# Two gated feed-forwards of a float32 network with seven block products in place of eight per weight unit

**Trace summary.** How to read it: one execution, slowest core, us unless ns; L and a number is a source line. 1 busy time by engine, 2 the same in 40 slices (tenths; PEclk the granted TensorE clock), 3 DMA queues, 4 the chain that set the end, 5 groups by cost and what they waited for, 6 DMA issues and landing times.

```text
span 2481.6 us, 35012 instructions
## 1 busy us (share of the span) xinstructions
PE 2462.3 (99%) x14580; PEld 2158.7 (87%) x14580; DVE 1340.7 (54%) x3165; ACT 550.7 (22%) x1084; POOL 167.0 (7%) x268
## 2 busy tenths in 40 slices
PE   9999999999999999999999999999999999999998
PEld 7879888987888898988898988897889889889888
DVE  6652774566268637598454579852625433325332
ACT  3451100144200022311041311023512111432101
POOL 2000110000031000011000121030000000000000
PEclk9999999999999999999999999999999999999999
DMA  7836885573389745588554488643244444335442
GB/s 224 225 101 199 292 292 200 147 191 107 121 304 316 239 149 150 205 307 297 174 155 135 139 303 303 239 149 103 89 149 153 153 144 145 123 115 167 152 148 77
DMA packets 403241, 457.95 MB, mean 185 GB/s; under 512 B 50751, under 2 KB 374776, under 8 KB 403084
## 3 DMA queue, kind: packets, MB, share of 16 engines
q1 hardware_dynamic: 370098, 340.53, 43.7%
q0 software_dynamic: 29936, 112.73, 12.5%
q10 hardware_dynamic: 3050, 2.46, 0.4%
HBM read 451.48 MB, written 1.29 MB: 182 GB/s over the span
## 4 chain that ended last, share of the span: by engine, by line
PE 92%; DVE 6%; issue 1%; ACT 0%; DMA 0%; ACTq 0%; DVEq 0%
PE job_bank L891 65%; PE job_bank L946 11%; PE mix_bank L946 4%; PE job_bank L1274 3%; DVE sb_arena L2534 3%; DVE sb_arena L2508 1%; PE mix_bank L1193 1%; PE mix_bank L1221 1%; PE job_bank L1249 1%; PE mix_bank L1235 1%; DVE sb_arena L2506 1%; PE mix_bank L1565 0%; PE mix_bank L922 0%; PE mix_bank L1340 0%; PE mix_bank L1520 0%
## 5 line engine op out<-in xcount | busy, mean ns | idle before, releaser
L891 PE MATMUL job_bank<-sb_h,sb_ring 128*128 128x256 f32 (+1 forms) x5920 | 1296.6, 380 | 0.1
L891 PEld LDWEIGHTS job_bank<-sb_h,sb_ring 128*128 128x128 f32 (+1 forms) x5920 | 1116.2, 190 | 164.1 <-issue 11.4
L891 PE MATMUL job_bank<-sb_arena,sb_ring 128*128 128x256 f32 x1840 | 400.3, 379 | 0.1
L891 PEld LDWEIGHTS job_bank<-sb_arena,sb_ring 128*128 128x128 f32 x1840 | 348.9, 190 | 49.8 <-issue 1.8
L2508 DVE SCALAR_TENSOR_TENSOR sb_arena<-sb_arena,sb_par 128x256 f32<-128x256 f32 x722 | 333.9, 502 | 13.3
L2534 DVE SCALAR_TENSOR_TENSOR sb_arena<-sb_arena,sb_c_act 128x256 f32<-128x256 f32 x672 | 325.9, 485 | 24.0
L1712 ACT ACTIVATE sb_arena<-job_bank 128x512 f32<-128x512 f32 x178 | 106.2, 597 | 1015.0 <-PE job_bank L891 951.5
L946 PE MATMUL job_bank<-sb_h,sb_ring 128*128 128x128 f32 x1600 | 184.1, 275 | 1.4 <-ACT sb_h L2004 1.4
L946 PEld LDWEIGHTS job_bank<-sb_h,sb_ring 128*128 128x128 f32 x1600 | 181.2, 192 | 1.8 <-issue 1.6
L832 POOL DMA_DIRECT2D sb_arena<-in_ada_w x96 | 84.9, 885 | 838.7 <-DVE sb_arena L2534 528.5
L2605 DVE TENSOR_TENSOR sb_arena<-sb_arena 128x512 f32<-128x512 f32 x44 | 30.6, 695 | 201.6 <-ACT sb_arena L1777 201.0
(11 more groups left out here) (447 smaller groups left out, 1700.7 us busy)
## 6 DMA issues: line engine op xcount, KB each, us to landing
sb_arena<-in_ada_w POOLq DMA_DIRECT2D x96, 1024.0 KB, 7.6
sb_ring<-in_ffn_w_up SPq DMA_DIRECT2D x88, 1024.0 KB, 5.1
sb_ring<-in_w_up SPq DMA_DIRECT2D x44, 1024.0 KB, 7.5
sb_ring<-in_ffn_w_down SPq DMA_DIRECT2D x32, 1024.0 KB, 5.0
sb_ring<-in_w_in SPq DMA_DIRECT2D x24, 1024.0 KB, 5.9
sb_ring<-in_w_down SPq DMA_DIRECT2D x16, 1024.0 KB, 6.2
sb_ring<-in_hg_w_in SPq DMA_DIRECT2D x16, 1024.0 KB, 5.5
sb_ring<-in_ml_w_up SPq DMA_DIRECT2D x16, 1024.0 KB, 5.5
```

Of the source, the lines that this page charges most:

```text
L891: mm = pe.matmul(o, st, mv, start=(k0 + k == 0 and t == 0), stop=(k0 + k == kn - 1), skip_group_check=True)
```

**Old kernel.**

- time, median of 3 runs: 2484.7 us (2483.79 to 2486.01)
- span of the profiled execution: 2481.6 us
- TensorE (PE) busy: 2462.3 us (99%)
- TensorE weight load (PEld) busy: 2158.7 us (87%)
- VectorE (DVE) busy: 1340.7 us (54%)
- ScalarE (ACT) busy: 550.7 us (22%)
- GpSimd (POOL) busy: 167.0 us (7%)
- memory read: 451.48 MB, 182 GB/s over the span

**Computes.**

```python
def causal_dwconv(x, w, b):
    width = w.shape[0]
    xp = jnp.pad(x, ((0, 0), (width - 1, 0), (0, 0)))
    y = lax.conv_general_dilated(xp, w[:, None, :].astype(x.dtype), window_strides=(1,), padding='VALID',
                                 dimension_numbers=('NWC', 'WIO', 'NWC'), feature_group_count=x.shape[-1])
    return y + b

def conv_ffn(h, w_up, conv_w, conv_b, w_down):
    u = causal_dwconv(h @ w_up, conv_w, conv_b)
    gate, val = jnp.split(u, 2, axis=-1)
    return (jax.nn.silu(gate) * val) @ w_down

def second_block(x, c, ...):
...
    for i in range(DEPTH_2):
...
        x = layer_norm(DN_ALPHA * x + (1.0 + gate1) * y, post_ln_g[i, 0], post_ln_b[i, 0])
        h = x * (1.0 + scale2) + shift2
        y = conv_ffn(h, ffn_w_up[i], ffn_conv_w[i], ffn_conv_b[i], ffn_w_down[i])
        x = layer_norm(DN_ALPHA * x + (1.0 + gate2) * y, post_ln_g[i, 1], post_ln_b[i, 1])
    return x
```

**Change tried.** Each weight unit A of a "fast" job is cut into four corners (half of its k-tiles by half of its columns), and the tokens' tile B into four (half of the k-tiles by half of the tokens). Seven block products of such corners and of their sums give the same result as eight. VectorE makes three sums of weight corners for each unit (`weight_forms`, in the part of the arena that held `toep`), GpSimd one in place in the ring (`third_forms`), and VectorE four sums of token corners for `h` and for each of the three groups of `fact` (`row_forms`). The seven results accumulate in four quarters of one bank; a part of it is read out by ScalarE in the middle of the job (`keep_mid`) and once at its end (`keep_corner`), and VectorE joins them (`join_tiles`, or `join_to_x` for the downward jobs). Fast jobs are, in layers 2 and 3, all up jobs but the first pair, and the first three downward jobs. TensorE issues the first three products of a job ahead of the last four of the job before. `rescale_x` moves behind the first weight and token sums. Some semaphores are shared to make room for new ones, and the final norm's rows lie elsewhere; neither changes what is computed.

```diff
+FAST_FROM = 2
+FAST_GATES = True
+FORM_SLOTS = 4
+FORMS = 3
...
+        half_k = 4
+        wforms = arena[:, 0:FORM_SLOTS * FORMS * half_k * P]\
+            .rearrange("p (s f k c) -> p s f k c", f=FORMS, k=half_k, c=P)
+        assert FORM_SLOTS * FORMS * half_k * P <= keep.at
+        hform = t2[:, :, :].rearrange("p k t -> p (k t)").rearrange("p (f k c) -> p f k c", f=4, c=P)
+        wide = ada_w.rearrange("p u k c -> p (u k c)")
+        fform = [wide[:, 4 * P * 4 * i:4 * P * (4 * i + kt // 2)].rearrange("p (f k c) -> p f k c", f=4, c=P)
+                 for i, kt in enumerate((8, 8, 6))]
...
+        def fast_up(l):
+            gates, values, _ = glu_jobs(2, l)
+            return [job for both in zip(gates[1:], values[1:]) for job in (both if FAST_GATES else both[1:])]
+        fast_jobs = [job for l in range(FAST_FROM, L2) for job in fast_up(l) + glu_jobs(2, l)[2][:-1]]
+        fast_no = {job[0]: n for n, job in enumerate(fast_jobs)}
+        fast_units = [made for job in fast_jobs for made in job[1]]
+        form_no = {unit: n for n, (unit, _, _) in enumerate(fast_units)}
+        def form_slot(unit):
+            return wforms[:, form_no[unit] % FORM_SLOTS, :, :, :]
+        def form_free(eng, unit):
+            if form_no[unit] >= FORM_SLOTS:
+                eng.wait_ge(s.unit_used, fast_units[form_no[unit] - FORM_SLOTS][0] + 1)
+        def tform_no(l, u=None):
+            return 3 * (4 * (l - FAST_FROM) + (0 if u is None else u + 1))
+        def corners(unit, kt):
+            w, n = slot(unit), kt // 2
+            return w[:, 0:n, 0:P], w[:, n:kt, 0:P], w[:, 0:n, P:UC], w[:, n:kt, P:UC]
...
+            def third_forms(l):
+                for job in fast_up(l) + glu_jobs(2, l)[2][:-1]:
+                    for unit, _, kt in job[1]:
+                        a11, _, a21, _ = corners(unit, kt)
+                        pool.wait_ge(s.form_first, form_no[unit] + 1)
+                        pool.tensor_tensor(a21, a21, a11, ALU.add).then_inc(s.form_third, 1)
...
+            def quarter(o, st, mv, first=False):
+                n = mv.shape[1]
+                for k in range(n):
+                    mm = pe.matmul(o, st[:, k, :], mv[:, k, :], start=(first and k == 0), stop=(k == n - 1),
+                                   skip_group_check=True)
+                return mm
+            def first_products(job, u, rows, forms, n_t):
+                j, made = job
+                unit, _, kt = made[u]
+                bank, f = quad(L[j % 4]), form_no[unit]
+                if u == 0 and j >= 4:
+                    pe.wait_ge(bank_read[j % 4], j // 4)
+                pe.wait_ge(unit_in[unit % RING], landed[unit])
+                a11, _, a21, _ = corners(unit, kt)
+                quarter(bank[:, 3, :], a11, rows[:, 0:kt // 2, 0:P], u == 0)
+                pe.wait_ge(s.form_first, f + 1)
+                pe.wait_ge(s.tform_ready, n_t + 1)
+                quarter(bank[:, 1, :], form_slot(unit)[:, 0, 0:kt // 2, :], forms[:, 0, :, :])
+                pe.wait_ge(s.form_third, f + 1)
+                pe.wait_ge(s.tform_ready, n_t + 2)
+                mm = quarter(bank[:, 2, :], a21, forms[:, 2, :, :])
+                if u == len(made) - 1:
+                    mm.then_inc(s.mid_ready, 1)
+            def cross_products(job, u, rows):
+                unit, _, kt = job[1][u]
+                _, a12, _, _ = corners(unit, kt)
+                quarter(quad(L[job[0] % 4])[:, 0, :], a12, rows[:, kt // 2:kt, 0:P])
+            def last_products(job, u, rows, forms, n_t, cross=True):
+                unit, _, kt = job[1][u]
+                bank = quad(L[job[0] % 4])
+                _, _, _, a22 = corners(unit, kt)
+                if u == 0:
+                    pe.wait_ge(s.mid_read, fast_no[job[0]] + 1)
+                if cross:
+                    cross_products(job, u, rows)
+                pe.wait_ge(s.form_last, form_no[unit] + 1)
+                pe.wait_ge(s.tform_ready, n_t + 3)
+                sums = form_slot(unit)
+                quarter(bank[:, 3, :], sums[:, 1, 0:kt // 2, :], forms[:, 1, :, :])
+                quarter(bank[:, 1, :], sums[:, 2, 0:kt // 2, :], rows[:, kt // 2:kt, P:T])
+                quarter(bank[:, 2, :], a22, forms[:, 3, :, :]).then_inc(s.unit_used, 1)
...
+            def fast_glu(l, before, ns):
+                gates, values, downs = glu_jobs(2, l)
+                ups = [job for both in zip(gates, values) for job in both]
+                heads(ups[:2], "mean", before, ns)
+                over_h = (h[:, :, :], hform, tform_no(l))
+                held = None
+                for job in ups[2:]:
+                    if job[0] in fast_no:
+                        first_products(job, 0, *over_h)
+                        if held:
+                            last_products(held, 0, *over_h)
+                        held = job
+                        continue
+                    stream = parts(job, h_tile)
+                    fill(stream, KD)
+                    if held:
+                        last_products(held, 0, *over_h)
+                        held = None
+                    fill(stream)
+                def over_f(u):
+                    return fact[:, 8 * u:min(8 * u + 8, FT), :], fform[u], tform_no(l, u)
+                def made_to(pair):
+                    products(pe, 2, l, pair)
+                d0, d1, d2, d3 = downs
+                made_to(1)
+                first_products(d0, 0, *over_f(0))
+                if held:
+                    last_products(held, 0, *over_h)
+                made_to(5)
+                first_products(d0, 1, *over_f(1))
+                made_to(7)
+                cross_products(d0, 0, over_f(0)[0])
+                cross_products(d0, 1, over_f(1)[0])
+                made_to(9)
+                first_products(d0, 2, *over_f(2))
+                first_products(d1, 0, *over_f(0))
+                made_to(10)
+                for u in range(3):
+                    last_products(d0, u, *over_f(u), cross=(u == 2))
+                first_products(d1, 1, *over_f(1))
+                first_products(d1, 2, *over_f(2))
+                first_products(d2, 0, *over_f(0))
+                for u in range(3):
+                    last_products(d1, u, *over_f(u))
+                last = l == L2 - 1
+                if last:
+                    read_out(pe, d0)
+                    turn_final((0, 1), range(NT))
+                first_products(d2, 1, *over_f(1))
+                first_products(d2, 2, *over_f(2))
+                def row_of(k):
+                    return fact[:, k, :]
+                tail = half_steps(d3, row_of, 0)
+                fill(tail, 2 * KD)
+                for u in range(3):
+                    last_products(d2, u, *over_f(u))
+                if last:
+                    read_out(pe, d1)
+                    turn_final((2, 3), range(NT)).then_inc(s.fin_turned, 1)
+                for mm in tail:
+                    pass
+                mm.then_inc(s.half_done, 1)
+                if last:
+                    last_tail(downs, row_of)
+                else:
+                    tail_rest(downs, row_of, "mean")
...
+            def keep_mid(job):
+                n = fast_no[job[0]]
+                act.wait_ge(s.mid_ready, n + 1)
+                if n >= 2:
+                    read_out(act, fast_jobs[n - 2])
+                act.activation(parts_kept[:, n % 2, 0:3 * P], L[job[0] % 4][:, P:4 * P], ACT.Copy).then_inc(s.mid_read, 1)
+            def keep_corner(job):
+                act.wait_ge(s.unit_used, done_units(job))
+                act.activation(parts_kept[:, fast_no[job[0]] % 2, 3 * P:4 * P], L[job[0] % 4][:, 3 * P:4 * P], ACT.Copy)\
+                   .then_inc(s.corner_read, 1)
+            def fast_glu(l):
+                gates, values, downs = glu_jobs(2, l)
+                off = FFN_TAPS - 1
+                def gate(i):
+                    act.wait_ge(s.gconv_ready, due(s.gconv_ready))
+                    act.activation(fcv[:, i % 2, 0:2, :], fcv[:, i % 2, 0:2, :], ACT.Silu).then_inc(s.sg_ready, 1)
+                held = None
+                act.wait_ge(s.pads_ready, due(s.pads_ready))
+                for i, (g, u) in enumerate(zip(gates, values)):
+                    for at, job in ((0, g), (2, u)):
+                        if job[0] in fast_no:
+                            keep_mid(job)
+                            if held:
+                                keep_corner(held)
+                            if at == 0 and i > 1:
+                                pass
+                            held = job
+                            continue
+                        if held:
+                            keep_corner(held)
+                            held = None
+                        if at == 0 and i >= 2:
+                            products(act, 2, l, i - 2)
+                        out_of(job, fraw[:, i % 2, at:at + 2, off:off + T])
+                    if i:
```

(183 more changed lines are left out.)

31 lines of the change are left out of this document (10 added, 21 removed).

**Effect.** The kernel now needs 1.1% more time.

The changed kernel takes 2512.39 us (median; 2511.81 to 2512.52) against 2484.53 us before: a ratio of 1.011, 95% interval 1.0096 to 1.0124. It is 28 us slower. The forecast was 2467 us, faster, with a range of 2448 to 2490.

A forecast was written before the change was run, and what follows sets the result against it. TensorE was taken to bound both changed layers, with VectorE becoming the bound by a little after the change. From 2484.7 us, 37 us of products came off and 19 us of waits and stalls came on: 2467 us, range 2448 to 2490.

The forecast's parts named there:

- the strongest way to the other side: In the up jobs, GpSimd's 1.12 us sum holds VectorE up at every unit: 44 us more, about 2510 us; slower, chance 0.17.
- the price: For GpSimd's sum holding VectorE up in the up jobs: 40 x 1.1 = 44 us more, VectorE at 7.5 us a unit.
- What the products are worth: On TensorE, up and downward jobs of both layers: seven block products save 0.65 us a unit, 56.5 x 0.65 = 37 us.
- VectorE's own load: In the up jobs, VectorE needs about 6.4 us a unit against TensorE's 6.25, so becomes the bound by a little.
- 8 us of waiting in each layer: Ahead of the downward jobs, TensorE waits for VectorE's work on the last pair: 16 us in all.
- starts and small stalls: A charge of 3 us in all, on top of the waiting ahead of the downward jobs.
- the sum of the prediction: For the whole kernel: 2484.7 - 37 + 19 = 2466.7 us.

**Why the prediction failed.**

**The main cause.** VectorE and GpSimd shut each other out while both add arrays that lie in SBUF. The change gives GpSimd one sum for each of 58 weight units (128x512 for 52 of them, 128x384 for the rest). It holds up VectorE's third weight sum, of the same size, which takes 1.64 us instead of 0.69. With that, VectorE needs 14.08 us for a pair of up jobs (start to start at the same line), where TensorE needed 13.8 us before and needs 12.5 us now. With GpSimd's sum cut to one column and all else kept, the kernel took 2468.1 us, against 2512.4 with the whole sum: this one operation costs 44 us, more than the seven products give.

**Which step failed.** The prediction added up VectorE's own sums and joins, and put the sum given to GpSimd at nothing, without a reason. It named the other case, that this sum holds VectorE up for its whole length at every unit, with 44 us and a time of about 2510 us, as the strongest way to the other side, and gave slower a chance of 0.17. Measured: 2512.4 us, and 44.3 us for the term. So the mechanism was seen and weighted wrongly.

That the price fits to 0.3 us is luck in part. It came from 1.1 us for each of 40 up units, with VectorE at 7.5 us a unit; measured, each third sum is 0.95 us late, and VectorE takes 7.0 us a unit. Between the two profiled executions, 2510.0 and 2468.2 us, TensorE's waits in the two layers fall from 46.4 to 15.6 us. These 30.8 us are not all of the 41.8. Most of the rest is TensorE at work for longer (2445.1 us against 2432.0 us busy, with the same 15936 records) at a lower mean granted clock (0.991 against 0.995), which the price left out.

**The sign that was there.** The rows chosen from the kernel before didn't show the two engines adding at once, but its trace does, in the very stretch from which GpSimd's 1.12 us was read. Three sums of GpSimd run there beside four convolution steps of VectorE, each with two inputs in SBUF. The first two lines are that stretch, the third is four such steps while GpSimd is idle:

```profile
1466.25 4.93 DVE L2508 SCALAR_TENSOR_TENSOR sb_arena<-sb_arena,sb_par 128x256 f32<-128x256 f32 x4
1466.77 3.53 POOL L779 TENSOR_TENSOR sb_arena<-sb_arena,sb_mlw 128x512 f32<-128x512 f32 x3
...
2301.29 1.80 DVE L2508 SCALAR_TENSOR_TENSOR sb_arena<-sb_arena,sb_par 128x256 f32<-128x256 f32 x4
```

They took 4.93 us instead of 1.80. What held them up there was not tested, but it speaks against a price of nothing.

**The rule behind it.** The Trainium skill, "SBUF — State Buffer", section "Who interferes with whom", states that a VectorE instruction with two SBUF inputs contends with a GpSimd instruction that reads SBUF, through an exclusive lock on ports that the two share, and that one with at most one SBUF input, outside the two-port modes, does not. The traces agree: 1.64 against 0.69 us for the first kind; for the second, with one input in PSUM, 0.43 and 0.41 us with GpSimd at work and 0.42 and 0.41 without. A step with its one input in SBUF (a `tensor_scalar`) was not free: with GpSimd's sum started later, one took 1.36 us instead of 0.41 in each of the two layers. Whether it ran in a two-port mode no run shows.

**What the products are worth: right.** A unit made of seven block products (records of 128 tokens) instead of eight (records of 256) was put at a gain of 0.65 us, 37 us in all. With all weight sums over one column the kernel took 2448.9 us, 35.8 us less than before, and TensorE had almost no gap.

**VectorE's own load: right, and in the right place.** It was put at 6.4 us for an up unit, a little over TensorE's 6.25, and charged at 19 us: 8 us of waiting in each layer ahead of the downward jobs, and 3 us of starts and small stalls. With GpSimd's sum cut to one column, a pair takes VectorE 12.18 us:

```profile
1965.07 0.68 DVE L2900 TENSOR_TENSOR sb_arena<-sb_ring 128x512 f32<-128x512 f32 x1
...
1977.25 0.69 DVE L2900 TENSOR_TENSOR sb_arena<-sb_ring 128x512 f32<-128x512 f32 x1
```

Two of the ten pairs take some 2.8 us more for their token sums, so the mean is 6.4 us a unit. From the kernel with all weight sums cut to one column to this one the time rises from 2448.9 to 2468.1 us: 19.2 us. The ups themselves hardly wait; TensorE waits 7.0 and 7.5 us ahead of the downward jobs, where the last pair passes through VectorE, against 0.5 us each without the sums: 13.5 us more. So the sum of the prediction, 2466.7 us, is within 1.4 us of the time of this kernel with GpSimd's sum cut to one column. That the 19 us came out so well is luck in part: the waits were put some 2 us too high, and the place of the small stalls was taken by something else, next point.

**A term that the prediction lacked: the clock after the wait.** The granted clock is the share of full speed that TensorE is given. With GpSimd's sum cut to one column, TensorE's first records behind the wait of 7.0 us go at half pace (first block); with all weight sums cut, behind a wait of 0.5 us, they don't (second block):

```profile
2025.47 1.62 PE L1023 MATMUL job_bank<-sb_arena 128*128 128x128 f32 x6 [6.98 <-DVE sb_arena L2910]
2026.88 3.19 PE L1023 MATMUL job_bank<-sb_arena,sb_ring 128*128 128x128 f32 x14
2029.87 1.66 PE L1023 MATMUL job_bank<-sb_arena 128*128 128x128 f32 x8
2031.36 1.06 PE L1023 MATMUL job_bank<-sb_arena,sb_ring 128*128 128x128 f32 x8
```

```profile
2018.73 0.91 PE L1023 MATMUL job_bank<-sb_arena 128*128 128x128 f32 x6 [0.47 <-DVE sb_arena L2910]
2019.47 1.73 PE L1023 MATMUL job_bank<-sb_arena,sb_ring 128*128 128x128 f32 x14
2021.04 1.06 PE L1023 MATMUL job_bank<-sb_arena 128*128 128x128 f32 x8
2021.93 1.06 PE L1023 MATMUL job_bank<-sb_arena,sb_ring 128*128 128x128 f32 x8
```

The same 28 records take 2031.36 - 2025.47 = 5.89 us in one and 3.20 us in the other; in layer 3 it is 5.66 against 3.20 us. That is 2.7 and 2.5 us. In windows of the kernel with GpSimd's sum cut (the granted clock is the third number from the right) TensorE's wait runs from 2018.5 to 2025.5:

```profile
2018.00:2020.00 2.00, 0.49 (x5) 0.30 (x3) 1.79 (x6) 0.00 (x0) 0.00 (x0) 1.00 0.05 19
2022.00:2024.00 2.00, 0.00 (x0) 0.00 (x0) 1.93 (x4) 0.00 (x0) 0.71 (x1) 0.50 0.00 0
2025.40:2030.00 4.60, 4.53 (x21) 4.56 (x22) 2.04 (x8) 0.49 (x1) 0.00 (x0) 0.50 0.00 0
2031.40:2062.00 30.60, 30.60 (x277) 30.60 (x276) 13.50 (x25) 1.67 (x4) 3.27 (x5) 1.00 0.57 188
```

The clock falls to the lower of its two levels (1.2 GHz) during the wait and is still there for some 5 us behind it. In the other kernel it is 1.00 throughout. The waits (13.5 us), this clock loss (5.2 us) and a wait of 1.1 us for a transfer in layer 3 make 19.8 of the 20.6 us between the two profiled executions.

**Could the sum have stood elsewhere?** Given to VectorE, as a fourth sum of 0.68 us (0.60 us from its start to the next one's), the kernel took 2491.0 us, 21 us less than the changed one though VectorE does more; started on GpSimd behind VectorE's last weight sum instead of its first, it took 2497.9 us. Both are still slower than before. No arrangement of this change that was run, and that computes everything, was faster than 2484.7 us.

**What stays open.** The wait of 7 us ahead of the downward jobs was not attacked by an order of its own (the last pair's product and token sums ahead of a weight sum). That the exclusion is a lock on shared ports is the account of the Trainium skill (the section named above); the runs show who waits for whom and for how long, and that the two operations with one input in PSUM were free of it.

**What to carry to other kernels.**

Before work is moved to an idle GpSimd, look at the busy engine next to it: if VectorE's operations there have two inputs in SBUF (or are a `tensor_scalar` that reads SBUF), price the move at nearly GpSimd's full duration on VectorE's timeline. Here a sum of 1.12 us on GpSimd made VectorE 0.95 us late, and the same sum on VectorE cost it 0.6 us, so giving the work away cost more than doing it. And when one term of a sum is known only as "free if the two don't collide", look in the trace for a stretch where the two engines work at once, and compare the operations there with the same ones elsewhere. Where there is none, work the sum out both ways and don't let the cheap one win unasked.

**What was not expected of the hardware.**

- GpSimd's sum waits too: four elements took it 0.71 us beside VectorE's sums of 128x512, and 0.21 us beside VectorE's short ones.
- An operation of 0.28 us on VectorE (128x128) took 1.36 us beside GpSimd's 128x512, and one of 0.69 us (128x512) took 1.64: delays of 1.08 and 0.95 us. The small one was held up as long as the large one.
- A VectorE step with a single input, in SBUF, was held up by GpSimd too (1.36 us instead of 0.41); two operations with one input in PSUM were not.
- Waits of TensorE of 7.0 and 7.5 us cost 2.7 and 2.5 us more behind them, through the granted clock; one of 0.5 us cost nothing more. Waits of 3.6 us in the changed kernel did either: 24 records took 2.79 us behind one (at 1946.58) and 4.41 us behind another (at 2005.67).
